# HGRN second pass: the first forget projection two heads ahead, scans and exponentials a slot ahead, two units of x by ScalarE

**Profile.** How to read it: one execution, slowest core, us unless ns; L and a number is a source line. 1 busy time by engine, 2 the same in 40 slices (tenths; PEclk the granted TensorE clock), 3 DMA queues, 4 the chain that set the end, 5 groups by cost and what they waited for, 6 DMA issues and landing times.

```text
span 988.2 us, 21973 instructions; the slowest of 8 cores (971.1 to 988.2 us)
## 1 busy us (share of the span) xinstructions
PE 855.2 (87%) x5358; PEld 474.5 (48%) x5358; DVE 621.9 (63%) x1428; ACT 502.9 (51%) x977; POOL 449.7 (46%) x630
## 2 busy tenths in 40 slices
PE   3889999999889997699989998888956689888996
PEld 2335644544445553354456565555634345454443
DVE  4425477777547875385347777787563478888435
ACT  3445366566456552264466676666534455454042
POOL 5032244444214767120315766676432468687400
PEclk9899799999989999899999999999977789998899
DMA  9365122332152836454163455564425466543934
GB/s 222 59 154 84 22 44 45 51 58 43 23 86 44 139 57 171 149 189 162 21 108 71 108 127 116 129 132 112 110 45 105 119 149 151 160 129 93 211 137 170
DMA packets 78803, 106.32 MB, mean 108 GB/s; under 512 B 4731, under 2 KB 63739, under 8 KB 78558
## 3 DMA queue, kind: packets, MB, share of 16 engines
q0 software_dynamic: 16960, 39.85, 25.3%
q1 hardware_dynamic: 61726, 65.08, 20.8%
HBM read 117.78 MB, written 26.98 MB: 146 GB/s over the span
## 4 chain that ended last, share of the span: by engine, by line
PE 59%; issue 11%; DVE 11%; DMA 6%; ACT 6%; POOL 5%; DVEq 1%; POOLq 0%; ACTq 0%; SPq 0%
PE bank L690 25%; PE bank L671 11%; PE bank L736 5%; DMA s_Cst<-sC 2%; PE bank L787 2%; DMA s_xtH<-x 2%; DVE s_KM L1707 2%; PE bank L475 1%; POOL s_hn L2207 1%; ACT s_Sb L1190 1%; PE bank L722 1%; PE bank L517 1%; POOL s_XA L2219 1%; ACT s_A L1099 1%; PE bank L745 1%
## 5 line engine op out<-in xcount | busy, mean ns | idle before, releaser
L690 PE MATMUL bank<-s_xnT,s_wr 128*128 128x384 bf16 (+1 forms) x1920 | 402.6, 359 | 33.5 <-ACT s_QS L1081 11.5
L690 PEld LDWEIGHTS bank<-s_xnT,s_wr 128*128 128x128 bf16 x1920 | 182.0, 100 | 192.4 <-issue 65.1
L1736 DVE SCALAR_TENSOR_TENSOR s_SG<-s_SG,s_Rt,bank 128x128 f32<-128x128 f32 x128 | 43.7, 341 | 97.6 <-PE bank L768 76.0
L2092 POOL TENSOR_TENSOR s_SQ<-s_Oh 128x384 bf16<-128x384 f32 (+1 forms) x40 | 40.3, 1007 | 92.4 <-ACT s_Oh L1164 67.1
L2073 POOL TENSOR_TENSOR s_QMf<-s_A,s_Rt 128x256 f32<-128x256 f32 x64 | 38.8, 637 | 94.9 <-ACT s_Rt L1112 94.9
L2103 POOL TENSOR_TENSOR s_On<-s_Oh,s_ssh 128x384 bf16<-128x384 f32 (+1 forms) x40 | 44.6, 1124 | 46.9 <-ACT s_ssh L1177 36.8
L1681 DVE TENSOR_TENSOR_SCAN s_AC<-s_msk,s_A 128x384 f32<-128x384 bf16 (+1 forms) x40 | 45.0, 1146 | 30.4 <-ACT s_A L1099 30.4
L2033 POOL DMA_DIRECT2D s_wr<-w_seq x60 | 35.5, 592 | 60.7 <-PE bank L690 47.9
L1326 ACT ACTIVATE s_junk<-s_Y 128x512 bf16<-128x512 f32 x34 | 21.4, 630 | 78.2 <-POOLq L314 48.2
L736 PE MATMUL bank<-s_wr,s_xnT 128*128 128x512 bf16 x272 | 59.0, 379 | 0.0
L1707 DVE SCALAR_TENSOR_TENSOR s_KM<-s_A,s_AC 128x384 bf16<-128x384 f32 (+1 forms) x40 | 43.3, 1110 | 21.9 <-ACT s_AC L1119 21.9
(11 more groups left out here) (269 smaller groups left out, 1876.8 us busy)
## 6 DMA issues: line engine op xcount, KB each, us to landing
s_wr<-w_seq POOLq DMA_DIRECT2D x60, 512.0 KB, 6.6
s_Y<-x SPq DMA_DIRECT2D x17, 512.0 KB, 6.6
y<-s_Y SPq DMA_DIRECT2D x17, 512.0 KB, 2.6
s_Sst<-sS SPq DMA_DIRECT2D x16, 512.0 KB, 5.1
sSo<-s_Sst SPq DMA_DIRECT2D x16, 512.0 KB, 4.3
s_Cst<-sC SPq DMA_DIRECT2D x16, 512.0 KB, 4.4
sCo<-s_Cst SPq DMA_DIRECT2D x16, 512.0 KB, 3.9
s_xtO<-x SPq DMA_DIRECT2D x9, 512.0 KB, 4.8
```

Source lines behind the costliest of these rows:

```text
L690: m = e.matmul(banks[b][:, 0:n], lhsT=wr[:, slot, k, :], rhs=xnT[:, k, c0:c0 + n], start=k == 0, stop=k == 7)
L1736: e.scalar_tensor_tensor(out=SG[:, h, :], in0=SG[:, h, :], scalar=Rt[h % 2][:, i:i + 1], in1=banks[ringU.of("u", p, h, i)][:, 0:128], op0= ...
```

**Old kernel.**

- time, median of 3 runs: 988.21 us (987.29 to 1031.75)
- profiled execution: 989.98 us, span of its slowest core 988.2 us
- PE busy: 855.2 us (87%)
- DVE busy: 621.9 us (63%)
- ACT busy: 502.9 us (51%)
- POOL busy: 449.7 us (46%)
- stretch 583.00 to 611.00 us (one head of pass 1): PE 25.12, DVE 21.87, ACT 18.36, POOL 18.60 us busy, granted clock 1.00
- chain that ended last: PE 59%, issue 11%, DVE 11%, DMA 6%, ACT 6%, POOL 5%

**Task.**

```python
xn = rmsnorm(x, g_norm)
proj = xn @ w_in                       # 1024 -> 7 x 1024
xm, zm, om, fh, qh, ih, zh = split(proj)
xc = silu(causal_conv(xm, conv_buf, conv_w, conv_b))      # 4 taps
...
logf = log(lb + (1.0 - lb) * sigmoid(fh))
kh = (1.0 - lb) * sigmoid(-fh)
qs = silu(qh)
# 8 heads of 128, in chunks of the sequence, b = cumsum(logf):
#   A = (qs * exp(b)) (kh * exp(-b))^T, causal;  o = A v + (qs * exp(b)) S
#   S = exp(b_last) * S + (kh * exp(b_last - b))^T v
oh = rmsnorm(o, h_norm) * silu(zh)
y = x + concat[hm, oh] @ w_out
```

**Patch.** Only pass 1 of the HGRN stage changes its order; the pass 0 branch of ScalarE's program is rewritten in a form of its own with the same order.

- TensorE: the fillers of a head h are shifted. The first forget unit of head h+2 (F0) is projected in slot 7 of head h, and the one of head 1 ahead of head 0; the rest moves forward, by up to one slot.
- ScalarE: the tanh of that forget unit follows in slot 7; the log of the forget gates stays in slot 1, the exponentials (exps) go from slot 4 to slot 3, behind the copy of the first output unit; convolution silus, z gates and key halves are placed anew; units 0 and 1 of x are copied out of PSUM by ScalarE.
- VectorE: scans (sums) and centring go from slots 2 and 3 to slots 1 and 2, the diagonals from slot 1 to slot 3, the key products (kmod) from slot 5 to 4; of x only unit 2 is left; the query product of unit 2 goes ahead of the first two state additions, the fourth state addition goes from slot 1 to the end of slot 2.
- GpSimd: the decay of the second half of the sample states goes from slot 1 to slot 2.

```diff
@@ -334,7 +334,7 @@
             return i // 4 if p == 0 else i // 3
 
         FILL = [[["f0"], ["f1"], ["x0"], ["x1"], ["q0"], ["q1"], ["z0", "c0"], ["z1", "c1"]],
-                [["f0", "f1"], ["f2"], ["x0", "x1"], ["x2"], ["q0", "q1"], ["c0", "q2"], ["c1", "z0"], ["z1", "z2", "c2"]]]
+                [["f1", "f2"], ["x0", "x1"], ["x2"], ["q0", "q1"], ["q2", "c0"], ["c1", "z0"], ["c2", "z1"], ["z2", "F0"]]]
 
         LAST = [[["x0"], ["x1"], ["c0"], ["c1"], ["g0"], ["g1"], [], []],
                 [["x0", "x1"], ["x2"], ["c0"], ["c1", "c2"], ["g0"], ["g1"], ["g2"], []]]
...
+        def xm_at(p, kc, u):
+            return a_xm.at(p, kc, u) if p == 1 and u < 2 else v_xm.at(p, kc, u)
...
-                b = hbank(ringD, ("xm", p, kc, u), v_xm, p, kc, u)
+                b = hbank(ringD, ("xm", p, kc, u), a_xm if p == 1 and u < 2 else v_xm, p, kc, u)
...
                 for u in range(nu):
                     fqz(p, 0, "z", u)
+                if p == 1:
+                    fqz(1, 1, "f", 0)
                 for h in range(8):
...
+                            elif kind == "F":
+                                if h < 6:
+                                    fqz(p, h + 2, "f", u)
...
+            def xm(kc, u):
+                c0, n, _, _ = units(1)[u]
+                e.wait_ge(*p_xm.at(1, kc, u))
+                e.activation(func=AF.Copy, out=XA[:, kc, 4 + c0:4 + c0 + n], in_=banks[ringD.of("xm", 1, kc, u)][:, 0:n]).then_inc(*a_xm.up(1, kc, u))
+
...
+            def slot1(h, s):
+
+                if s == 0:
+                    kmt(1, h, 0)
+                    if h > 0:
+                        out_copy(1, h - 1, 2)
+                        s_final(h - 1)
+                        key_halves(1, h, 1)
+                    if h < 7:
+                        forget(1, h + 1, 1)
+                        forget(1, h + 1, 2)
+                elif s == 1:
+                    for u in range(3):
+                        logf(1, h + 1, u)
+                    kmt(1, h, 1)
+                elif s == 2:
+                    xm(h, 0)
+                    xm(h, 1)
+                elif s == 3:
+                    if h > 0:
+                        post(1, h - 1)
+                    out_copy(1, h, 0)
+                    exps(1, h + 1)
+                elif s == 4:
+                    kmt(1, h, 2)
+                    query(1, h + 1, 0)
+                    query(1, h + 1, 1)
+                elif s == 5:
+                    query(1, h + 1, 2)
+                    conv_silu(1, h, 0)
+                elif s == 6:
+                    conv_silu(1, h, 1)
+                    zgate(1, h + 1, 0)
+                    key_halves(1, h + 1, 0)
+                    out_copy(1, h, 1)
+                elif s == 7:
+                    conv_silu(1, h, 2)
+                    zgate(1, h + 1, 1)
+                    hs_state(h, 0)
+                    hs_state(h, 1)
+                    zgate(1, h + 1, 2)
+                    if h < 6:
+                        forget(1, h + 2, 0)
...
                 if s == 1 and p == 1:
                     kmt(p, 7, 1)
+                    xm(7, 0)
+                elif s == 2 and p == 1:
+                    xm(7, 1)
                 elif s == 2 and p == 0:
...
@@ -1236,77 +1327,17 @@
                     zgate(p, 0, u)
                 for part in range(p + 1):
                     key_halves(p, 0, part)
+                if p == 1:
+                    forget(1, 1, 0)
                 for h in range(8):
                     nx = h < 7
                     for s in range(8):
                         if h == 7 and s > 0:
                             last_head(p, s)
-                        elif s == 0:
-                            kmt(p, h, 0)
-                            if h > 0:
-                                conv_silu(p, h - 1, nu - 1)
-                                out_copy(p, h - 1, nu - 1)
-                                if p == 1:
-                                    s_final(h - 1)
-                                    key_halves(p, h, 1)
-                            if nx:
-                                forget(p, h + 1, 0)
-                        elif s == 1:
-                            if nx:
-                                forget(p, h + 1, 1)
-                            if p == 1:
-                                kmt(p, h, 1)
-                                if nx:
-                                    forget(p, h + 1, 2)
-                            if nx:
-                                for u in range(nu):
-                                    logf(p, h + 1, u)
-                        elif s == 2:
-                            if p == 0:
-                                kmt(p, h, 1)
-                        elif s == 3:
-                            if h > 0:
-                                post(p, h - 1)
-                            if p == 1:
-                                out_copy(p, h, 0)
-                        elif s == 4:
-                            if p == 1:
-                                kmt(p, h, 2)
-                            if nx:
-                                exps(p, h + 1)
-                            if p == 0:
-                                out_copy(p, h, 0)
-                            elif nx:
-                                query(p, h + 1, 0)
-                                query(p, h + 1, 1)
-                        elif s == 5:
-                            if p == 1:
-                                conv_silu(p, h, 0)
-                            if nx:
-                                query(p, h + 1, 2 * p)
-                        elif s == 6:
-                            if nx and p == 0:
-                                query(p, h + 1, 1)
-                            if nx and p == 1:
-                                key_halves(p, h + 1, 0)
-                            if p == 1:
-                                conv_silu(p, h, 1)
-                            if nx:
-                                zgate(p, h + 1, 0)
-                            if p == 1:
-                                out_copy(p, h, 1)
-                        elif s == 7:
-                            if nx and p == 0:
-                                key_halves(p, h + 1, 0)
-                            if p == 0:
-                                conv_silu(p, h, 0)
-                            if nx:
-                                zgate(p, h + 1, 1)
-                            if p == 1:
-                                hs_state(h, 0)
-                                hs_state(h, 1)
-                                if nx:
-                                    zgate(p, h + 1, 2)
+                        elif p == 0:
+                            slot0(h, s)
+                        else:
+                            slot1(h, s)
                 out_copy(p, 7, nu - 1)
                 if p == 1:
                     s_final(7)
...
@@ -1815,47 +1846,41 @@
 
                 if s == 0 and h > 0:
                     kmod(1, h, 2)
+                    qmod(1, h, 2)
                     hs_add(h - 1, 0)
                     hs_add(h - 1, 1)
-                    qmod(1, h, 2)
                 elif s == 1:
-                    if h < 7:
-                        diag(1, h + 1)
+                    sums(1, h + 1, 0)
+                    sums(1, h + 1, 1)
+                    if h > 0:
+                        hs_add(h - 1, 2)
+                elif s == 2:
                     if h > 0:
                         squares(1, h - 1, 2)
-                        hs_add(h - 1, 2)
+                    sums(1, h + 1, 2)
+                    centre(1, h + 1)
+                    if h > 0:
                         hs_add(h - 1, 3)
-                elif s == 2 and h < 7:
-                    for u in range(2):
-                        sums(1, h + 1, u)
                 elif s == 3:
-                    if h < 7:
-                        sums(1, h + 1, 2)
-                    xm(1, h, 0)
-                    if h < 7:
-                        centre(1, h + 1)
+                    diag(1, h + 1)
+                    xm(1, h, 2)
                 elif s == 4:
-                    xm(1, h, 1)
-                    xm(1, h, 2)
+                    kmod(1, h + 1, 0)
+                    kmod(1, h + 1, 1)
                 elif s == 5:
                     if h > 0:
                         mix(1, h - 1, 0)
                     hs_mask(h)
-                    if h < 7:
-                        kmod(1, h + 1, 0)
-                        kmod(1, h + 1, 1)
                 elif s == 6:
                     if h > 0:
                         mix(1, h - 1, 1)
                     squares(1, h, 0)
-                    if h < 7:
-                        qmod(1, h + 1, 0)
+                    qmod(1, h + 1, 0)
                     hs_q(h)
                 elif s == 7:
                     if h > 0:
                         mix(1, h - 1, 2)
-                    if h < 7:
-                        qmod(1, h + 1, 1)
```

(46 more changed lines are left out.)

**Outcome.** New time over old: 1.0339, so slower.

The change made the kernel slower: 1021.36 us (median), a ratio of 1.0339 to the kernel before, 95% interval 1.0309 to 1.0369, which is about 33.5 us. Some executions of every kernel are slower by some per cent because the cores of one die are granted a lower clock (the 1031.75 us in the table of the kernel before is one); ratios and intervals here are of the others.

What follows compares the result with a forecast made beforehand. The prediction took late exponentials, holding TensorE at query banks, as the bound: 36 us over heads 1 to 6, 2 to 5 us further waits, about 3 given back; 988 + 37 = 1025 us, range 1008 to 1040.

Steps and rivals of the forecast that it cites:

- main cause: HGRN second pass: late fourth state addition delays decay, normalising, first output copy, then exponentials, which start 5.3 us later.
- The size per head: Heads 1 to 6: queries 5.8 us later, so each head takes about 6 us more, 36 us in all.
- 3.6, 0.6, 1.0 and 0.5 us: Behind the addition's end at 598.1: decay 3.6, weight load 0.6, normalising 1.0, copy 0.5; exponentials start at about 603.6.
- the sum: Whole kernel: 988 us before plus 37 us, mostly six heads at about 6 us each, makes 1025 us.
- The place of the wait: TensorE stops for the first query's PSUM bank, needed after the same amount of work as before (602.93).
- The further waits: TensorE in heads 1 to 6: 2 to 5 us of waits behind the longer VectorE slots.
- The other side: Addition early enough: exponentials start at 597.4, bank waits vanish, time about 977 us; chance of faster 0.04.

**Why the prediction was right.**

The measured 1021 us stand against a forecast of 1025 us with a range of 1008 to 1040 us. Direction and main cause held; the composition of the loss did not in two places, and what the rest of the change would bring was misjudged.

- **The main cause held.** The change moves VectorE's addition of the fourth quarter of the sample states behind the third scan and the centring. GpSimd's decay of these states waits for it, ahead of the normalising of the last head; ScalarE's copy of the first output unit waits for the normalising; and the exponentials stand behind the copy. The forecast named this chain. With the addition put back right behind the third one and all else of the change kept, the kernel took 991.6 us, a ratio of 1.002 (0.999 to 1.005) to the kernel before; with that addition and the decay alone made late in the kernel before, it took 1027.1 us, 1.036 (1.030 to 1.042). Of 35.3 us that the change adds over seven heads (from the first to the last of the matmuls on the sample states, mean of 8 cores), 28.9 go with this line. It is the same 0.68 us of work at another place.
- **The size per head was right by luck: two errors cancel.** The forecast had ScalarE's activations of the queries 5.8 us later in each of six heads and called the total about 6 us. (Its terms, 3.6, 0.6, 1.0 and 0.5 us behind the addition, add up to 0.2 us more than it wrote.) A head did grow from 28.1 to 33.9 us. But, counted from the start of the head's sample matmuls, the queries came only 3.9 us later (at 22.79 us against 18.87): the decay took 2.8 us, where the sum had the 3.6 us of the kernel before, and the addition ended 13.6 us into the head instead of 14.7. What makes up for the missing 1.9 us is a term that the sum did not have, the lower clock. TensorE stood idle for 3.65 us, and over the next 6 us, 1.3 us of them idle too, its granted clock was 0.51, the lower level of 1.2 GHz for nearly all of that time: eight matmuls of a projection took 2.60 us instead of 1.46 and four of a convolution 1.44 instead of 0.81, together 1.8 us. With 30 unread matmuls put into each wait, two heads of the profiled core kept the full clock and took 32.1 us; the four in which it fell took 33.9 us on average, again 1.8 us more. By the Trainium skill (TensorE: Matmul & The Clock Gate, Part 1: The HAM clock gate), "the default state is throttled, and activity releases the throttle"; the trace agrees in part, as more matmuls in the wait made the kernel faster (1014.4 against 1021.4 us) but did not keep the clock up in four heads of six.
- **The place of the wait was wrong.** The forecast had TensorE stop at the bank of the first query. It stops at an earlier instruction, for 3.65 us, at the transposes of the normalised output, whose one PSUM bank is emptied by a ScalarE copy of the transposed keys that stands behind both exponentials. The query bank then costs 0.96 us more. Both waits come from the same late exponentials, so the sum was not hurt. The further waits, for which the sum had 2 to 5 us behind VectorE's longer slots, were not there: those for VectorE's masks fell from 4.1 to 1.2 us over all heads, and 4.0 us for ScalarE's copies of x are new.
- **The other side was wrong in size.** The forecast was that with an early enough addition the bank waits vanish and the time is about 977 us. With the addition early the time is 991.6 us, no gain at all. The logs of the forget gates do start 2.0 us sooner within the head (6.26 against 8.24 us), but the exponentials start 0.75 us later than before the change (15.62 against 14.87). Two things eat the lead: the third and fourth additions, an update, a mask and a reduction of squares stand between the second and the third scan; and VectorE's subtraction of the chunk centres, which took 0.69 us, takes 1.83 us when it meets GpSimd's normalising. And in the place of 9.9 us for query banks TensorE waits 3.9 us for queries, 10.5 us for masks (4.1 before) and 4.0 us for ScalarE's copies of x, over all heads. In two of six heads of the profiled core the clock fell as well (0.94, heads of 29.9 and 30.1 us; the others took 28.4 to 29.4).
- **A second path went unseen.** With GpSimd's decay put behind the normalising, the exponentials were free of the addition and TensorE's wait of 21.9 us was down to 3.3, yet the kernel still took 1.4% more than before (0.5 to 2.3%). One reason is that the copy of the sample decays, between the two exponentials, waits for the same decay (2.25 us). The other is made by that order alone: in the last head the decay waits behind the normalising, and the states reach TensorE 7.0 us late. The clock falls there too (0.94 to 0.95 in four of seven heads).

The whole loss lies in these heads: as means of 8 cores the stretch of seven heads grew by 35.3 us and the span by 35.5. The 33.5 us are those of the slowest core.

What stays open: no run has the exponentials ahead of the copy of the first output unit with the addition late, or the copy of the keys ahead of the exponentials, so what these two places in ScalarE's order cost by themselves is not shown. How much of the late addition's cost is clock over all cores was bounded from below, not measured: the filled waits won 5.7 us over seven heads, and the clock still fell in most of them.

**What to carry to other kernels.**

Before an instruction is moved back within an engine's order, follow its result through every engine to whatever waits on it in program order: here 0.7 us of VectorE work, which in its old place did not hold the exponentials, reached them through GpSimd and ScalarE and cost 3%. When a chain is pulled forward, count the small operations that other engines wait for (state additions, masks) on both sides: behind the chain one addition cost 28.9 us over seven heads; ahead of it, the additions used up most of the chain's lead of 2.0 us a head, and no order tried here was faster than the one before the change. And price an idle stretch on TensorE with what comes behind it: the wait here was 4.6 us a head, and the lower clock added about 1.8 us.

**What the runs showed of the hardware.**

- After 3.65 us without a matmul TensorE's granted clock was 0.51 for 6 us (617.50 to 623.50 us of the changed kernel), which is the lower of its two levels, 1.2 GHz, for nearly all of them; eight matmuls took 2.60 us there and 1.46 us at 1.00. With the wait filled by matmuls but for 0.3 to 0.4 us, and a wait of 1.0 us soon behind it, the clock still fell in four of six heads of one core (the eight matmuls took 2.42 to 2.69 us) and stayed up in the other two (1.46 us), though the order of work was the same.
- VectorE's subtraction of one SBUF tile from another (128x512, fp32) took 0.69 us in every head before and after the change, and 1.82 to 1.83 us in all six heads with the addition early, where GpSimd's normalising ran beside it: in one head VectorE from 600.17 to 602.00 us, GpSimd from 600.60 to 601.44. By the Trainium skill (SBUF — State Buffer, SBUF: two separate sides), a VectorE instruction with two SBUF inputs and a GpSimd instruction that reads SBUF take a shared port pair by an exclusive lock, and the first to start holds it. The trace is in keeping with the two excluding each other, since VectorE ended 0.56 us behind GpSimd, most of its undisturbed 0.69 us. On who holds it the recorded starts differ: VectorE's is the earlier by 0.43 us, and VectorE is the one that took longer.
- GpSimd's decay of half the sample states, four instructions of one shape, took 3.63 us in a head of the kernel before, beside VectorE's scans; in a head of the changed kernel the second half took 2.77 us beside VectorE's masks and copies, and the first half 2.32 us where VectorE mostly waited.
